# LayerNorm sums added on VectorE with one ones-product each, and four uncentred up pairs corrected at their eviction, in a hybrid transformer layer on eight cores

## Chip, cores and metric

One Trainium2 chip, all eight cores, one program. Each core computes 128 of the 1024 tokens (and two halo tokens ahead of them, 130 in all) with a full copy of the weights in HBM; the cores exchange nothing. The metric is the device time in microseconds of the slowest core. Every shape below is partitions x elements per partition.

## Reference

The layer, cut to the part that matters here (fp32 throughout, D = 1024):

```python
x = _layer_norm(ALPHA * x + mixer(x), g0, b0)
x = _layer_norm(ALPHA * x + cross_attention(x, mem), g1, b1)
a, g = split(x @ w_up)               # 2 x 2816 columns
a = causal_conv3(a) + conv_b
x = _layer_norm(ALPHA * x + (gelu(a) * g) @ w_down, g2, b2)

def _layer_norm(x, g, b):
    mu = mean(x); var = mean((x - mu) ** 2)
    return (x - mu) * rsqrt(var + 1e-5) * g + b
```

## The kernel before

Activations are held transposed: channels on the 128 partitions, eight groups `k` of them, 130 tokens along the free axis. A weight matrix is worked through in *pairs*: one pair is two blocks of 128 output channels (`f` = 0, 1), each with eight matmuls over `k` (16 fp32 matmuls, 1 MB of weights). The stages that follow one another on TensorE around the change are: `km` (memory keys), `wo` (mixer output, 4 pairs), `vm` (memory values, 3 pairs in a split format of 48 matmuls), `xq` (cross-attention queries, 4 pairs), the cross-attention itself, `xo` (its output, 4 pairs), `up` (22 pairs: one block of `a`, one of `g` each) and `down` (4 pairs).

The order on each engine is written out by hand, in one instruction stream per engine, and semaphores tie the streams together. Pair outputs go to PSUM banks; `up` pairs take banks 4, 5, 6, 7 in turn, so pair `up` i waits (`wait_banks`) until VectorE has emptied `up` i - 4. Weights come by DMAs on SP's queue into 14 buffers (`RAW`); a load is issued when the pair that used the buffer before is done, 12 to 14 pairs ahead of its use in `xo` and `up`.

LayerNorm 0 lies in the `vm` stage, LayerNorm 1 between `xo` and `up`. Because channels are on partitions, the sum over channels is a matmul with a matrix `ONES` filled with 1/1024: `pe_sums` multiplies the eight groups of the row sum `rt` (RT) into bank 0 and so has the mean on every partition; `dve_ln_begin` subtracts it from `rt` in place (VectorE); ScalarE squares (SQ); `pe_variance` multiplies the eight groups of squares into bank 1; `dve_ln_end` and `act_ln_sqrt` make rstd in `LNT`; then VectorE, GpSimd and ScalarE write the normalised `xf` (XF), whose halo columns `dve_ln_mask` masks.

Two `up` pairs do not wait for `xf` (`UNSCALED = 2`). `pe_unscaled_pair` runs them on `cg` (CG): the centred rows times the gain g, 130 columns, and a 131st column with the bias b. Their product lacks only the factor rstd per token, which VectorE puts in when it empties them (`if i < UNSCALED`): the 131st column's product is copied to `MX`, and a row is `(product * rstd + bias product) * ONEM`, `ONEM` being the halo mask. An ordinary `up` pair is emptied by three convolution steps (CV), GELU on ScalarE (GL), and one product (HP). From the third pair on VectorE also splits an earlier HP (`dve_hp_split`, HPL). Ahead of the first ordinary pair `pe_turn_residual` transposes `xf` for the residual.

`chain(...)` lets VectorE wait on its own semaphore until an instruction has finished, before one that reads its result.

Of the kernel before, what the change touches and what calls it, by code (L numbers as in the profile page):

```python
# [21 lines left out]
ALU = mybir.AluOpType  # L22
ACT = mybir.ActivationFunctionType
# [228 lines left out]
def hybrid_layer(nc, xT, x_own, memT, w_slots, w_ff, b_ff, b_cols, su_bias, valid_u, valid_k, fox_halo_mask,  # L252
                 ca_mask, ca_halo_mask, halo_on, g_row, b_row, back_count, lam_re, lam_im, log_dt, b_re, b_im, c_re, c_im,
                 ssm_d, rel, rel_halo, conv, ln_cols, cum_scratch, out):
    with ExitStack() as ctx:
# [80 lines left out]
        WDL = {b: at(f"WDL{b}", RAW_KB[b], 2048, F32R) for b in sorted({HOME[q // 2] for q in DOWN_PIECES})}  # L336
        CG, ONEM = at("CG", 35.5, KD * (OWN + 1)), at("ONEM", 61.25, OWN)
        CV, GL = at("CV", 62, 2 * QN), at("GL", 63, 2 * QN)
# [16 lines left out]
        rt, sq, xf, qx, mgd, xres = (v3(t, KD, OWN) for t in (RT, SQ, XF, QX, MGD, XRES))  # L355
        cg = v3(CG, KD, OWN + 1)
        ktf, ktc, vf, vc = v3(KTF, PAIRS, S), v3(KTC, PAIRS, CAK), v3(VF, 8, HALF), v3(VC, 6, HALF)
# [15 lines left out]
        def raw_piece(q):  # L373
# [39 lines left out]
        dv = sem("dve_chain")  # L413
        lns = [{n: sem(f"ln{k}_{n}") for n in ("mean", "centred", "squared", "var", "veps", "sqrt", "rstd",
                                               "normed0", "normed", "scaled0",
                                               "scaled", "masked")} for k in range(2)]
# [103 lines left out]
        def pe_unscaled_pair(pe, m):  # L520

            dst = pair_out(m, OWN + 1)
            wait_banks(pe, m)
            wait_loaded(pe, m)
            for f in range(2):
                for k in range(KD):
                    if f == 0 and k % 4 == 0:
                        pe.wait_ge(*((lns[1]["squared"] if k else lns[1]["centred"]), 3))
                    w = raw_piece(PAIR_PIECE[m][k // 4])
                    c0 = k % 4 * 256 + f * P  # L530
                    mm = pe.matmul(dst[:, f, :], w[:, c0:c0 + P], cg[:, k, :], start=(k == 0), stop=(k == KD - 1))  # L531
            mm.then_inc(pair_done, 1)
# [382 lines left out]

        def pe_sums(pe, dst, src, w, ready, done):

            for k in range(KD):
                if k % 2 == 0:
                    pe.wait_ge(*ready(k // 2))  # L920
                mm = pe.matmul(dst[:, 0:w], ONES[:, :], src[:, k, :], start=(k == 0), stop=(k == KD - 1))
            mm.then_inc(done, 1)

        halves_of = lambda h: slice(4 * h, 4 * h + 4)

        def pe_variance(pe, which, x2, w):
            ln = lns[which]
            for k in range(KD):
                if k % 4 == 0:
                    pe.wait_ge(ln["squared"], k // 4 + 1)  # L930
                mm = pe.matmul(bank(1)[:, 0:w], ONES[:, :], x2[:, k, :], start=(k == 0), stop=(k == KD - 1))
            mm.then_inc(ln["var"], 1)

        def pe_ln(pe, which, x, x2, w, ready):
            pe_sums(pe, bank(0), x, w, ready, lns[which]["mean"])
            pe_variance(pe, which, x2, w)

# [26 lines left out]

        def dve_ln_gain(dve):

            dve.wait_ge(lns[1]["centred"], 1)
            for k in range(4):
                cp = dve.tensor_scalar(cg[:, k, 0:OWN], rt[:, k, :], ln_col(1, 0, k), None, ALU.mult)
            cp.then_inc(lns[1]["centred"], 1)  # L970

        def ln_col(which, c, k):
# [20 lines left out]
        def act_ln_gain(act):  # L993

            for k in range(4, KD):
                cp = act.activation(cg[:, k, 0:OWN], rt[:, k, :], ACT.Copy, scale=ln_col(1, 0, k))
            cp.then_inc(lns[1]["squared"], 1)

# [358 lines left out]
        def _(act):  # L1357
# [144 lines left out]
            act.wait_ge(xa["out"], XH_HEADS)  # L1502
            act.activation(cg[:, :, OWN], LNC[:, 3 * KD:4 * KD], ACT.Copy)
            act_ln_begin(act, 1, rt, sq, OWN)
            act_ln_gain(act)
            act_ln_sqrt(act, 1, OWN)
            act_ln_scale(act, 1, rt, xf, OWN)
            for i, m in enumerate(STAGE_PAIRS["up"]):
                if i == 2:
# [17 lines left out]
        def _(pe):  # L1527
# [127 lines left out]
        def _(dve):  # L1655
# [223 lines left out]
            def after_pair(m):  # L1879
# [87 lines left out]
            dve_ln_begin(dve, 1, rt, OWN)  # L1967
            dve_ln_gain(dve)
            dve_ln_end(dve, 1, rt, xf, OWN, chain)
            dve_ln_mask(dve)  # L1970
            for i, m in enumerate(STAGE_PAIRS["up"]):
# [5 lines left out]
                if i < UNSCALED:  # L1977
                    ps = pair_out(m, OWN + 1)
                    row, gate = LNT[:, 0:OWN], LNT[:, (2 * i + 1) * OWN:(2 * i + 1) * OWN + QN]
                    rstd = LNT[:, 2 * OWN:3 * OWN]  # L1980
                    shift = MX[:, 2 * i:2 * i + 2]
# [3 lines left out]
                    chain(STT(row, row, shift[:, 0:1], ONEM[:, :], ALU.add, ALU.mult))  # L1985
                for n in range(3):
# [124 lines left out]
```

## Time and profile before

| | us |
|---|---|
| median of 3 runs | 612.67 (612.5 to 613.63) |
| profiled execution, span of its slowest core (core 4) | 610.5 |
| spans of the eight cores | 607.4 to 610.5 |
| TensorE busy on core 4 | 592.5 |
| VectorE busy | 326.8 |
| ScalarE busy | 202.2 |
| GpSimd busy | 92.9 |

The span runs from the first to the last instruction on the core. The time of the profiled execution is given as this span only; it is 2.2 us below the median of the timed runs, and 2.0 to 3.1 us below the single ones. Times in the rows below are from the start of the span.

### The profile page before, as it was taken

What the parts mean: (1) busy time and instruction counts of PE and PEld (TensorE: products, weight loads), DVE (VectorE), ACT (ScalarE), POOL (GpSimd) and SP (SyncE); (2) the same over time, 40 slices, a digit from 0 to 9 for tenths busy, and PEclk for the clock granted to TensorE, in tenths of its full rate; (3) what the DMA queues carried; (4) which work ended last, traced back from release to release, by engine and by line L of the source; (5) the groups of instructions that cost most, each with busy time, mean ns of one, the idle gap of its engine ahead of it and who ended that gap; (6) DMA issues with size and microseconds to landing.
All of it is one profiled execution on the core that took longest, in us unless ns stands there. A gap on an engine that the chain in (4) does not pass through costs nothing.

```text
span 610.5 us, 11896 instructions; the slowest of 8 cores (607.4 to 610.5 us)
## 1 busy us (share of the span) xinstructions
PE 592.5 (97%) x4963; PEld 558.1 (91%) x4963; DVE 326.8 (54%) x892; ACT 202.2 (33%) x406; POOL 92.9 (15%) x160
## 2 busy tenths in 40 slices
PE   6999999999999999999999999999999999999994
PEld 6989887799999999987888989999999999999994
DVE  3789992465767664124641535440513174446894
ACT  3728314212122211233552634331424042113670
POOL 3300000000044466302320620000101010000000
PEclk7999999999999999999999999999999999999998
DMA  7812213010110223699995855999484988999201
GB/s 215 248 56 88 71 31 107 1 70 3 70 52 19 105 74 143 166 301 324 319 355 180 288 200 162 304 341 358 156 280 159 298 290 281 285 305 297 76 1 34
DMA packets 19610, 108.56 MB, mean 178 GB/s; under 512 B 3346, under 2 KB 4914, under 8 KB 8420
## 3 DMA queue, kind: packets, MB, share of 16 engines
q1 hardware_dynamic: 15408, 97.01, 47.8%
q0 software_dynamic: 3568, 10.73, 6.3%
q8 instruction: 39, 0.64, 0.4%
q10 hardware_dynamic: 580, 0.06, 0.1%
q14 instruction: 15, 0.12, 0.1%
HBM read 107.23 MB, written 0.56 MB: 177 GB/s over the span
## 4 chain that ended last, share of the span: by engine, by line
PE 91%; DVE 3%; DMA 2%; ACT 2%; SPq 1%; issue 1%; DVEq 0%
PE PS L516 32%; PE PS L592 17%; PE PS L600 13%; PE PS L1615 8%; PE PS L1133 5%; PE PS L787 2%; PE PS L801 2%; DMA RAW<-in_w_slots 2%; PE PS L634 1%; PE PS L849 1%; PE PS L575 1%; PE PS L531 1%; PE PS L671 1%; PE PS L684 1%; PE PS L853 1%; PE PS L1092 1%
## 5 line engine op out<-in xcount | busy, mean ns | idle before, releaser
L516 PE MATMUL PS<-XF,RAW 128*128 128x130 f32 (+1 forms) x768 | 86.3, 275 | 0.0
L516 PEld LDWEIGHTS PS<-XF,RAW 128*128 128x128 f32 x768 | 86.0, 191 | 0.2 <-issue 0.2
L592 PE MATMUL PS<-WH,XH 128*128 128x256 f32 x280 | 80.3, 287 | 0.0
L592 PE MATMUL PS<-WL,XH 128*128 128x256 f32 x280 | 78.6, 281 | 0.0
L592 PE MATMUL PS<-WH,XL 128*128 128x256 f32 x280 | 78.5, 281 | 0.0
L516 PE MATMUL PS<-XRES,RAW 128*128 128x130 f32 x512 | 60.0, 276 | 0.0
L516 PEld LDWEIGHTS PS<-XRES,RAW 128*128 128x128 f32 x512 | 58.3, 190 | 1.2 <-issue 1.0
L592 PEld LDWEIGHTS PS<-WH,XH 128*128 128x128 f32 x280 | 52.7, 188 | 2.3 <-ACT VC L613 0.4
L592 PEld LDWEIGHTS PS<-WL,XH 128*128 128x128 f32 x280 | 52.8, 188 | 0.0
L592 PEld LDWEIGHTS PS<-WH,XL 128*128 128x128 f32 x280 | 52.7, 188 | 0.0
L600 PE MATMUL PS<-XH,WH 128*128 128x512 f32 (+1 forms) x128 | 46.6, 364 | 0.0
L600 PE MATMUL PS<-XH,WL 128*128 128x512 f32 (+1 forms) x128 | 46.0, 360 | 0.0
L600 PE MATMUL PS<-XL,WH 128*128 128x512 f32 (+1 forms) x128 | 46.0, 359 | 0.0
L895 DVE CUSTOM_DVE_ANT_0 SB<-PS,MB 128x1024 f32<-128x1024 f32 (+1 forms) x16 | 16.4, 1025 | 32.6 <-PE PS L787 17.2
L495 DVE TENSOR_TENSOR WKL<-RAW,WKH 128x1024 fp32r<-128x1024 f32 x16 | 18.9, 1221 | 17.5 <-ACT WKH L488 17.5
L600 PEld LDWEIGHTS PS<-XH,WH 128*128 128x128 f32 x128 | 24.1, 188 | 3.3
L600 PEld LDWEIGHTS PS<-XH,WL 128*128 128x128 f32 x128 | 24.1, 188 | 2.8
L600 PEld LDWEIGHTS PS<-XL,WH 128*128 128x128 f32 x128 | 24.1, 188 | 2.7
L735 POOL TENSOR_TENSOR YG<-T 128x130 f32<-128x130 f32 x16 | 7.7, 480 | 122.7 <-DVE T L700 122.6
L1171 DVE TENSOR_TENSOR WDL<-RAW,WDH 128x1024 fp32r<-128x1024 f32 (+1 forms) x24 | 25.8, 1129 | 0.0
L1512 ACT ACTIVATE GL<-CV 128x128 f32<-128x128 f32 x22 | 6.8, 310 | 56.8 <-DVE CV L1991 56.8
L1133 PE MATMUL PS<-WDH,HPH 128*128 128x256 f32 x88 | 25.0, 284 | 0.0
(378 smaller groups left out, 1252.9 us busy)
## 6 DMA issues: line engine op xcount, KB each, us to landing
RAW<-in_w_slots SPq DMA_DIRECT2D x87, 1024.0 KB, 6.7
XRAW<-in_xT SPq DMA_DIRECT2D x8, 513.0 KB, 8.4
MB<-cum_scratch POOLq DMA_DIRECT2D x8, 512.0 KB, 15.7
MB<-in_rel POOLq DMA_DIRECT2D x8, 320.0 KB, 5.6
RAW<-in_w_slots SPq DMA_DIRECT2D x8, 128.0 KB, 10.7
MRAW<-in_memT POOLq DMA_DIRECT2D x1, 1024.0 KB, 16.2
XRES<-in_x_own POOLq DMA_DIRECT2D x1, 520.0 KB, 4.7
GROW<-in_g_row POOLq DMA_DIRECT2D x1, 512.0 KB, 9.6
```

The lines of the kernel that those rows point to most:

```text
L495: dve.tensor_tensor(WKL[HOME[n]][:, c], RAWS[HOME[n]][:, c], WKH[i % 2][:, c].bitcast(F32), ALU.subtract).then_inc(mem_lo, 1)
L516: mm = pe.matmul(dst[:, f, t], w[:, c0:c0 + P], x[:, k, t], start=(k == 0), stop=(k == nk - 1))
L592: mm = pe.matmul(dst[:, 0:256], x_[:, k, p0:p0 + P], w_(q)[:, w], start=(k == 0 and x_ is xh and w_ is wh), stop=(k == KD - 1 and x_ is xl ...
L600: mm = pe.matmul(dst[:, 0:n], w_(q)[:, w], x_[:, k, p0:p0 + n], start=(k == 0 and i == 0), stop=(k == KD - 1 and i == 2))
L735: pool.tensor_tensor(YG[:, g:g + OWN], t4(0), t4(1), ALU.add).then_inc(yadd, 1)
L787: mm = pe.matmul(PS[:, c0:c0 + w], q[r, p, HALO:OWN], keys[r, p, k0 + c:k0 + c + w], start=True, stop=(kind != "fox" or not last))
L801: mm = pe.transpose(turn_bank(u, g)[:, i * P:(i + 1) * P], src[:, col:col + P], IDN[:, :])
L895: dve.tensor_tensor_reduce(prob_tile(u)[:, 0:n], PS[:, c0:c0 + n], bias, 1.0, LOWEST, ALU.add, ALU.max, MX[:, b:b + 1]).then_inc(s_sum, 1)
L1133: mm = pe.matmul(dst, hp_tile(x, k), w, start=(k == 0 and i == 0), stop=(k == FF_TILES - 1 and i == 2))
L1171: dve.tensor_tensor(WDL[HOME[q // 2]][:, c0:c0 + w], raw_piece(q)[:, 0:w], WDH[d % WD_RING][:, 0:w].bitcast(F32), ALU.subtract).then_inc(w ...
L1512: act.activation(GL[:, i % 2 * QN:(i % 2 + 1) * QN], CV[:, i % 2 * QN:(i % 2 + 1) * QN], ACT.Gelu_apprx_tanh).then_inc(gelu_done, 1)
L1615: mm = pe.matmul(dst[:, f, :], a, b, start=(k == 0 and t == 0), stop=(k == KD - 1 and t == 2))
```

## The change

Three parts. (1) In both LayerNorms VectorE adds up the eight groups of `rt` as the pairs of `wo` and `xo` come (`dve_ln_add`), and the eight groups of squares with one reduction (`dve_ln_add_squares`), so that `pe_mean` and `pe_variance` are one matmul with `ONES` each instead of eight. (2) The `up` pairs that run without `xf` are four instead of two, and they run on `rt * g` *before* the mean is subtracted. ScalarE writes `cg` pair by pair during `xo` (`act_ln_gain`; group 7 is VectorE's), and a 132nd column holds -g, whose product times mean and rstd takes the mean out again at the eviction (two more operations on VectorE for each of these pairs). (3) TensorE's order changes: the mean's matmul stands after `up` 0, the variance's after `up` 1, the transposes of the residual after `up` 3.

```diff
-UNSCALED = 2
+UNSCALED = 4
@@ pe_unscaled_pair
-            dst = pair_out(m, OWN + 1)
+            dst = pair_out(m, OWN + 2)
...
-                    if f == 0 and k % 4 == 0:
-                        pe.wait_ge(*((lns[1]["squared"] if k else lns[1]["centred"]), 3))
+                    if f == 0 and k % 2 == 0:
+                        pe.wait_ge(gained, k // 2 + 1)
+                    if f == 0 and k == KD - 1:
+                        pe.wait_ge(lns[1]["added"], 1)
@@ in place of pe_sums and pe_variance over eight groups
+        def pe_mean(pe, which, w):
+            pe.wait_ge(lns[which]["added"], which + 1)
+            pe.matmul(bank(0)[:, 0:w], ONES[:, :], LNT[:, 0:w], start=True, stop=True).then_inc(lns[which]["mean"], 1)
+        def pe_variance(pe, which, w):
+            pe.wait_ge(lns[which]["added"], which + 2)
+            pe.matmul(bank(1)[:, 0:w], ONES[:, :], LNT[:, 3 * OWN:3 * OWN + w], start=True,
+                      stop=True).then_inc(lns[which]["var"], 1)
+        def dve_ln_add(dve, which, x, j, chain):
+            acc = LNT[:, 0:2 * OWN].rearrange("p (f n) -> p f n", f=2)
+            if j:
+                chain(dve.tensor_tensor(acc, x[:, 0:2, :] if j == 1 else acc, x[:, 2 * j:2 * j + 2, :], ALU.add))
+            if j == 3:
+                dve.tensor_tensor(LNT[:, 0:OWN], LNT[:, 0:OWN], LNT[:, OWN:2 * OWN],
+                                  ALU.add).then_inc(lns[which]["added"], 1)
+        def dve_ln_add_squares(dve, which, x2):
+            dve.wait_ge(lns[which]["squared"], 2)
+            dve.reduce_sum(LNT[:, 3 * OWN:4 * OWN], x2.rearrange("p k t -> p t k"),
+                           AXX).then_inc(lns[which]["added"], 1)
@@ act_ln_gain, now ahead of act_ln_begin
-            for k in range(4, KD):
-                cp = act.activation(cg[:, k, 0:OWN], rt[:, k, :], ACT.Copy, scale=ln_col(1, 0, k))
+            act.activation(cg[:, :, OWN], LNC[:, 3 * KD:4 * KD], ACT.Copy)
+            act.activation(cg[:, :, OWN + 1], LNC[:, 2 * KD:3 * KD], ACT.Copy, scale=-1.0)
+            for j, m in enumerate(STAGE_PAIRS["xo"]):
+                act.wait_ge(*emptied(m))
+                for k in range(2 * j, min(2 * j + 2, KD - 1)):
+                    cp = act.activation(cg[:, k, 0:OWN], rt[:, k, :], ACT.Copy, scale=ln_col(1, 0, k))
+                cp.then_inc(gained, 1)
@@ eviction of an unscaled pair on VectorE
-                    row, gate = LNT[:, 0:OWN], LNT[:, (2 * i + 1) * OWN:(2 * i + 1) * OWN + QN]
+                    row, gate = LNT[:, 0:OWN], LNT[:, OWN:OWN + QN]
+                    rstd, mean = LNT[:, 2 * OWN:3 * OWN], LNT[:, 3 * OWN:4 * OWN]
+                    if i == 0:
+                        chain(TT(mean, rstd, bank(0)[:, 0:OWN], ALU.mult))
...
-                    dve.tensor_copy(shift.unsqueeze(2), ps[:, :, OWN:OWN + 1])
+                    chain(dve.tensor_copy(shift, ps[:, :, OWN:OWN + 2]))
                     TT(gate, ps[:, 1, HALO:OWN], rstd[:, HALO:OWN], ALU.mult)
                     chain(TT(row, ps[:, 0, 0:OWN], rstd, ALU.mult))
+                    STT(gate, mean[:, HALO:OWN], shift[:, 1, 1:2], gate, ALU.mult, ALU.add)
+                    chain(STT(row, mean, shift[:, 0, 1:2], row, ALU.mult, ALU.add))
```

`dve_ln_gain`, VectorE's four CG products after the centring, is gone; `dve_ln_add` and, for the last pair, one CG product stand behind each eviction of `wo` and `xo`.

TensorE's stream from the last `xo` pair on, before (RT and SQ are the row sums and squares, RAW_n the weight buffers, IDN the identity):

```order
L516 MATMUL PS<-OXP,RAW_108 128x130 x16
L921 MATMUL PS<-RT,ONES 128x130 x8
L931 MATMUL PS<-SQ,ONES 128x130 x8
L531 MATMUL PS<-CG,RAW_114 128x131 x16
L531 MATMUL PS<-CG,RAW_115 128x131 x16
L1108 MATMUL PS<-IDN,XF 128x128 x8
L516 MATMUL PS<-XF,RAW_116 128x130 x8
L516 MATMUL PS<-XF,RAW_116 128x128 x8
```

And the same stretch now, to the first pair on `xf`:

```order
L518 MATMUL PS<-OXP,RAW_108 128x130 x16
L535 MATMUL PS<-CG,RAW_114 128x132 x16
L925 MATMUL PS<-LNT,ONES 128x130
L535 MATMUL PS<-CG,RAW_115 128x132 x16
L930 MATMUL PS<-LNT,ONES 128x130
L535 MATMUL PS<-CG,RAW_116 128x132 x16
L535 MATMUL PS<-CG,RAW_117 128x132 x16
L1115 MATMUL PS<-IDN,XF 128x128 x8
L518 MATMUL PS<-XF,RAW_109 128x130 x8
```

The LayerNorm's matmuls stood ahead of the first `up` pair; they now stand behind the first and the second, and the transposes moved behind the fourth. VectorE's stream where it turns to the first `up` pair, before:

```order
L1017 TENSOR_SCALAR XF<-XF,DC 128x4x2 [waits ln1_scaled]
L1982 COPY MX<-PS 128x2 [waits pair_done]
L1983 TENSOR_TENSOR LNT<-PS,LNT 128x128
L1984 TENSOR_TENSOR LNT<-PS,LNT 128x130
L1985 SCALAR_TENSOR_TENSOR LNT<-LNT,MX,ONEM 128x130 [waits dve_chain]
L1989 TENSOR_SCALAR CV<-LNT,CONV 128x128 [waits dve_chain]
L1991 SCALAR_TENSOR_TENSOR CV<-LNT,CONV,CV 128x128 [waits conv_step] x2
L1998 SCALAR_TENSOR_TENSOR HP<-LNT,MX,GL 128x128 [waits gelu_done]
```

And now (the first row of L1999 is for the first pair only, the others come four times):

```order
L1024 TENSOR_SCALAR XF<-XF,DC 128x4x2 [waits ln1_scaled]
L1999 TENSOR_TENSOR LNT<-LNT,PS 128x130 [waits pair_done]
L2001 COPY MX<-PS 128x4 [waits dve_chain]
L2002 TENSOR_TENSOR LNT<-PS,LNT 128x128 [waits dve_chain]
L2003 TENSOR_TENSOR LNT<-PS,LNT 128x130
L2004 SCALAR_TENSOR_TENSOR LNT<-LNT,MX 128x128 [waits dve_chain]
L2005 SCALAR_TENSOR_TENSOR LNT<-LNT,MX 128x130
L2006 SCALAR_TENSOR_TENSOR LNT<-LNT,MX,ONEM 128x130 [waits dve_chain]
L2010 TENSOR_SCALAR CV<-LNT,CONV 128x128 [waits dve_chain]
L2012 SCALAR_TENSOR_TENSOR CV<-LNT,CONV,CV 128x128 [waits conv_step] x2
L2019 SCALAR_TENSOR_TENSOR HP<-LNT,MX,GL 128x128 [waits gelu_done]
```

Ahead of the convolution there are two more products with MX and two more waits of VectorE on itself, for four pairs instead of two.

## Rows read from the trace of the kernel before

**Rows 1.** The page of core 4: busy time and share of each engine.

```profile
PE 592.5 (97%) x4963; PEld 558.1 (91%) x4963; DVE 326.8 (54%) x892; ACT 202.2 (33%) x406; POOL 92.9 (15%) x160
```

**Rows 2.** The chain that ended last, in order of time: start, us, what.

```profile
425.64 1.79 PE PS L921 x16
427.43 5.75 PE PS L1615 x48
433.19 1.79 PE PS L931 x16
...
485.92 1.80 PE PS L921 x16
...
489.16 2.06 PE PS L931 x16
491.22 7.20 PE PS L531 x64
498.42 0.87 PE PS L1108 x8
499.30 71.53 PE PS L516 x640
```

**Rows 3.** VectorE in LayerNorm 0, by time: start, us, instruction, idle before.

```profile
428.69 2.36 DVE L495 TENSOR_TENSOR WKL<-RAW,WKH 128x1024 fp32r<-128x1024 f32 x2
```

**Rows 4.** ScalarE's squares in LayerNorm 0 and in LayerNorm 1, by time.

```profile
429.59 1.15 ACT L990 ACTIVATE SQ<-RT 128x520 f32<-128x520 f32 x2
...
488.48 1.24 ACT L990 ACTIVATE SQ<-RT 128x520 f32<-128x520 f32 x2 [14.70 <-DVE RT L942]
```

**Rows 5.** VectorE from LayerNorm 1 into the up pairs, by time.

```profile
487.75 1.30 DVE L942 TENSOR_TENSOR RT<-RT,PS 128x520 f32<-128x520 f32 x2 [1.36 <-PE PS L921]
...
491.26 0.29 DVE L950 TENSOR_SCALAR LNT<-PS 128x130 f32<-128x130 f32 x1 [1.42 <-PE PS L931]
...
497.79 0.15 DVE L1982 COPY MX<-PS 128x2 f32<-128x2 f32 x1
...
500.33 0.35 DVE L1998 SCALAR_TENSOR_TENSOR HP<-LNT,MX,GL 128x128 f32<-128x128 f32 x1 [0.38 <-ACT GL L1512]
500.61 0.15 DVE L1982 COPY MX<-PS 128x2 f32<-128x2 f32 x1
500.68 0.28 DVE L1983 TENSOR_TENSOR LNT<-PS,LNT 128x128 f32<-128x128 f32 x1
...
505.24 0.28 DVE L1149 TENSOR_TENSOR HPL<-HP,HPH 128x128 fp32r<-128x128 f32 x1
```

**Rows 6.** Groups of VectorE's instructions by shape: busy us, mean ns of one.

```profile
L652 DVE TENSOR_REDUCE R<-GT 128x14 f32<-128x224 f32 x32 | 10.9, 381 | 0.6
...
L1704 DVE TENSOR_TENSOR SP<-PRM 128x16 f32<-128x16 f32 x8 | 1.5, 187 | 0.3
...
L1706 DVE TENSOR_TENSOR SP<-SP 128x16 f32<-128x16 f32 x8 | 1.4, 175 | 0.3
```

**Rows 7.** TensorE's idle times near the start, cores 3 and 5.

```profile
8.33 1.10 PE L551 MATMUL PS<-WH,XH 128*128 128x256 f32 x7 [1.73 <-ACT XH L1369]
...
12.41 1.09 PE L551 MATMUL PS<-WH,XH 128*128 128x256 f32 x7 [1.78 <-ACT XH L1369]
```

**Rows 8.** Stretches 5 to 15 us and 484 to 494 us, cores 3 and 5; columns named in each first line.

```profile
core 3: us, PE busy (x) PEld busy (x) DVE busy (x) ACT busy (x) POOL busy (x), PEclk, DMA share, GB/s
5.00:15.00 10.00, 8.00 (x49) 7.51 (x48) 5.10 (x10) 5.40 (x12) 0.90 (x4) 0.83 0.91 293
484.00:494.00 10.00, 8.54 (x76) 8.35 (x75) 6.93 (x17) 3.44 (x9) 1.71 (x1) 1.00 0.97 328
...
core 5: us, PE busy (x) PEld busy (x) DVE busy (x) ACT busy (x) POOL busy (x), PEclk, DMA share, GB/s
5.00:15.00 10.00, 7.09 (x52) 6.60 (x51) 5.04 (x9) 5.65 (x12) 0.90 (x4) 1.00 0.94 287
```

**Rows 9.** DMA issues from 500 to 520 us: count, KB each, us to landing.

```profile
RAW<-in_w_slots SPq DMA_DIRECT2D x5, 1024.0 KB, 5.7
```

More of the change, by code:

```diff
@@ L336, in hybrid_layer @@
         WDL = {b: at(f"WDL{b}", RAW_KB[b], 2048, F32R) for b in sorted({HOME[q // 2] for q in DOWN_PIECES})}
[L337 removed]
+        CG, ONEM = at("CG", 35.5, KD * (OWN + 2)), at("ONEM", 61.25, OWN)
         CV, GL = at("CV", 62, 2 * QN), at("GL", 63, 2 * QN)
@@ L355, in hybrid_layer @@
         rt, sq, xf, qx, mgd, xres = (v3(t, KD, OWN) for t in (RT, SQ, XF, QX, MGD, XRES))
-        cg = v3(CG, KD, OWN + 1)
+        cg = v3(CG, KD, OWN + 2)
         ktf, ktc, vf, vc = v3(KTF, PAIRS, S), v3(KTC, PAIRS, CAK), v3(VF, 8, HALF), v3(VC, 6, HALF)
@@ L413, in hybrid_layer @@
         dv = sem("dve_chain")
-        lns = [{n: sem(f"ln{k}_{n}") for n in ("mean", "centred", "squared", "var", "veps", "sqrt", "rstd",
+        lns = [{n: sem(f"ln{k}_{n}") for n in ("added", "mean", "centred", "squared", "var", "veps", "sqrt", "rstd",
                                                "normed0", "normed", "scaled0",
-                                               "scaled", "masked")} for k in range(2)]
+                                               "scaled")} for k in range(2)]
+        lns[1]["masked"] = sem("ln1_masked")
         ln3 = {n: sem("ln3_" + n) for n in ("params", "turned", "copied", "stats", "step", "sqrt",
@@ L421, in hybrid_layer @@
         conv_step, gelu_done = sem("conv_step"), sem("gelu_done")
+        gained = sem("ln1_gained")
         out_stored = sem("out_stored")
@@ L913, in dve_normalise @@
             dve.tensor_scalar(x, x, MX[:, 6 + b:7 + b], None, ALU.mult).then_inc(p_ready, 1)
[L916 to L922, printed above, removed]
-        halves_of = lambda h: slice(4 * h, 4 * h + 4)
[L926 to L936, printed above, removed]
+        halves_of = lambda h: slice(4 * h, 4 * h + 4)
+        def pe_mean(pe, which, w):
[16 more added lines that the diff above has]
+                           AXX).then_inc(lns[which]["added"], 1)
         def dve_ln_begin(dve, which, x, w):
@@ L963, in dve_ln_end @@
             sc.then_inc(ln["scaled0"], 1)
[L965 to L970, printed above, removed]
         def ln_col(which, c, k):
@@ L1502, in _ @@
             act.wait_ge(xa["out"], XH_HEADS)
-            act.activation(cg[:, :, OWN], LNC[:, 3 * KD:4 * KD], ACT.Copy)
+            act_ln_gain(act)
             act_ln_begin(act, 1, rt, sq, OWN)
-            act_ln_gain(act)
             act_ln_sqrt(act, 1, OWN)
@@ L1508, in _ @@
             for i, m in enumerate(STAGE_PAIRS["up"]):
-                if i == 2:
+                if i == UNSCALED:
                     act_residual(act)
@@ L1625, in _ @@
                 if j == 0:
-                    pe_sums(pe, bank(0), rt, OWN, lambda i: emptied(PAIR0["wo"] + i), lns[0]["mean"])
+                    pe_mean(pe, 0, OWN)
                 elif j == 1:
-                    pe_variance(pe, 0, sq, OWN)
+                    pe_variance(pe, 0, OWN)
             for m in STAGE_PAIRS["xq"]:
@@ L1641, in _ @@
                 pe_pair(pe, m, oxp, lambda i: (xa["out"], 2 * i + 2))
-            pe_ln(pe, 1, rt, sq, OWN, lambda i: emptied(PAIR0["xo"] + i))
             for i, m in enumerate(STAGE_PAIRS["up"]):
-                if i == 2:
+                if i == 1:
+                    pe_mean(pe, 1, OWN)
+                elif i == 2:
+                    pe_variance(pe, 1, OWN)
+                if i == UNSCALED:
                     pe_turn_residual(pe)
@@ L1910, in after_pair @@
                     STT(rt[:, two, :], xres[:, two, :], DOUBLED * ALPHA, ps, ALU.mult, ALU.add).then_inc(pr_dve, 1)
+                    dve.wait_ge(*emptied(m))
+                    dve_ln_add(dve, 0, rt, j, chain)
                 else:
                     STT(rt[:, two, :], xf[:, two, :], ALPHA, ps, ALU.mult, ALU.add).then_inc(pr_dve, 1)
+                    dve.wait_ge(*emptied(m))
+                    if j == 3:
+                        TS(cg[:, KD - 1, 0:OWN], rt[:, KD - 1, :], ln_col(1, 0, KD - 1), None,
+                           ALU.mult).then_inc(lns[1]["added"], 1)
+                    dve_ln_add(dve, 1, rt, j, chain)
             def halo_queries(kind, q):
@@ L1953, in _ @@
                     dve_kv_split(dve, 6)
+                    dve_ln_add_squares(dve, 0, sq)
                 elif j == 1:
@@ L1967, in _ @@
             dve_ln_begin(dve, 1, rt, OWN)
-            dve_ln_gain(dve)
+            dve_ln_add_squares(dve, 1, sq)
             dve_ln_end(dve, 1, rt, xf, OWN, chain)
@@ L1977, in _ @@
                 if i < UNSCALED:
-                    ps = pair_out(m, OWN + 1)
-                    row, gate = LNT[:, 0:OWN], LNT[:, (2 * i + 1) * OWN:(2 * i + 1) * OWN + QN]
-                    rstd = LNT[:, 2 * OWN:3 * OWN]
-                    shift = MX[:, 2 * i:2 * i + 2]
-                    dve.tensor_copy(shift.unsqueeze(2), ps[:, :, OWN:OWN + 1])
+                    ps = pair_out(m, OWN + 2)
+                    row, gate = LNT[:, 0:OWN], LNT[:, OWN:OWN + QN]
+                    rstd, mean = LNT[:, 2 * OWN:3 * OWN], LNT[:, 3 * OWN:4 * OWN]
+                    if i == 0:
+                        chain(TT(mean, rstd, bank(0)[:, 0:OWN], ALU.mult))
+                    shift = MX[:, 4 * (i % 2):4 * (i % 2) + 4].rearrange("p (f c) -> p f c", f=2)
+                    chain(dve.tensor_copy(shift, ps[:, :, OWN:OWN + 2]))
                     TT(gate, ps[:, 1, HALO:OWN], rstd[:, HALO:OWN], ALU.mult)
                     chain(TT(row, ps[:, 0, 0:OWN], rstd, ALU.mult))
-                    chain(STT(row, row, shift[:, 0:1], ONEM[:, :], ALU.add, ALU.mult))
+                    STT(gate, mean[:, HALO:OWN], shift[:, 1, 1:2], gate, ALU.mult, ALU.add)
+                    chain(STT(row, mean, shift[:, 0, 1:2], row, ALU.mult, ALU.add))
+                    chain(STT(row, row, shift[:, 0, 0:1], ONEM[:, :], ALU.add, ALU.mult))
                 for n in range(3):
@@ L1997, in _ @@
                 if i < UNSCALED:
-                    STT(hp[:, i, :], gate, shift[:, 1:2], gl, ALU.add, ALU.mult).then_inc(pr_dve, 1)
+                    STT(hp[:, i, :], gate, shift[:, 1, 0:1], gl, ALU.add, ALU.mult).then_inc(pr_dve, 1)
                 else:
```

1 line of the change is left out of this document (removed).

## The prediction

> **What bounds the kernel now.** The page comes first: TensorE is busy for 97% of the span of core 4, VectorE for 54%, ScalarE for 33% [rows 1]. A time saved on TensorE counts unless something else makes it wait, so the chain of waits comes next. In both LayerNorms it lies on TensorE. In LayerNorm 0 it goes ones-products (1.79 us), a memory-value pair (5.75), ones-products (1.79), with no gap [rows 2]. In LayerNorm 1 the first group of products runs from 485.92 to 487.72, the second only from 489.16 (1.44 us of wait, for the centring and the squares), and takes 2.06 instead of 1.79 [rows 2]. Then come the two pairs on centred rows (7.20 for 64 records), the transposes (0.87) and twenty ordinary pairs, 71.53 us, 3.58 each, without a gap [rows 2]. Last I read VectorE and ScalarE by time in the two LayerNorms, since they decide how early TensorE may go on. The weights don't: a load lands 5.7 us after its issue [rows 9], and it is issued 12 to 14 pairs of 3.58 us ahead.
>
> **What TensorE does less and more.** Eight products cost 1.79, so one costs 0.224. Four groups of eight become four of one: 28 x 0.224 = 6.27 us less, 3.13 in each LayerNorm. In LayerNorm 1 the 1.44 of wait and the 0.27 of slow start can go too, because `up` 0 and `up` 1 now lie where TensorE stood. A pair with 131 columns takes 3.60, an ordinary one 3.58 [rows 2]; I take 3.62 with 132 columns, so 2 x 0.02 + 2 x 0.04 = 0.12 more. If nothing else were in the way the change would bring 3.13 + 3.13 + 1.71 - 0.12 = 7.85 us. Two places take part of it back.
>
> **LayerNorm 0.** The mean is ready 1.57 us sooner and `vm` 1 ends at 425.64 + 0.22 + 5.75 = 431.6. The variance then needs the squares and VectorE's reduction of them. ScalarE's squares do not come sooner: they stand behind a weight split and a table load and end at 429.59 + 1.15 = 430.74 [rows 4]. VectorE's own weight split took 2.36 and started right behind the centring [rows 3], so it is done before that. The reduction of 1040 elements is in no row. The nearest is a reduction of 224 elements in 381 ns [rows 6]; at one element in 1.04 ns (which leaves 0.15 for the start) 1040 take 1.24. Bounds: 1.2, and 2.3 if it goes at half that rate, as it reads with a step of 130 elements. The nearest rows for steps are products of 16 elements, 187 ns with inputs 17 apart and 175 with inputs side by side [rows 6]; half rate would have added 17 ns, so they lean to the fast end without settling it. I take 1.24. The variance's product starts at 430.74 + 0.03 + 1.24 + 0.04 = 432.05, 0.43 after the pair's end, and being a single one it shows its fill, 0.16 more. So LayerNorm 0 gives 3.13 - 0.6 = 2.5 us. What follows the variance (rstd and the first half of `xf`) lies behind `vm` 2 as before.
>
> **LayerNorm 1.** I count from the end of the last `xo` pair, 485.92. TensorE: `up` 0 needs the CG groups. ScalarE was idle for 14.70 us before its squares [rows 4], so its seven copies and two columns are hidden. Only groups 6 and 7 come after the last `xo` eviction: that eviction and one copy on either engine, each under 0.65 (half of two 520-wide operations, 1.24 and 1.30 [rows 4, 5]), so by 1.3 at the latest, and they are wanted 6 x 0.224 = 1.3 and 1.6 us into the pair. VectorE's sums are at most four operations under 0.65 in a pair's 3.58. All this costs nothing while that cover holds; gone, the price is their own length, under 1 us. So TensorE does four pairs, two products and the transposes without a stop: 4 x 3.62 + 0.45 + 0.87 = 15.8. Then `up` 4 wants bank 4, which `up` 0 holds until VectorE has emptied it.
>
> VectorE: the mean is there at 3.85. The centring (1.30 for two halves [rows 5]) and the squares (1.24, starting 0.73 after it [rows 4, 5]) end at 5.86, the reduction at 7.13, before `up` 1 ends at 7.47; the variance is there at 7.70. From that point VectorE took 497.79 - 491.26 = 6.53 until its first eviction [rows 5], as its work there does not change: 14.26. The product of mean and rstd, about 0.3 (130 elements; the 128-wide product took 0.28 [rows 5]), makes it 14.57. An eviction took 500.33 + 0.35 - 497.79 = 2.89, from one to the next 2.82 [rows 5]. Added: a wait behind the copy (0.15 long, after which the next started at 0.07: 0.12 more), one product of 0.28 and one of 0.35 + 0.04 with its wait, 0.79 together. The first eviction therefore ends at 14.57 + 3.68 = 18.25. **TensorE waits 2.45 us ahead of `up` 4**, where it did not wait before. After that the two engines go side by side: an eviction each 3.61 us, or 3.8 with the split (0.28 [rows 5], 0.2 of it not overlapped) from the third on, against a pair of 3.58. The fourth ends at 14.57 + 3.61 + 3.61 + 3.81 + 3.68 = 29.28; `up` 7 starts then and ends at 33.05. Before, `up` 7 ended at 499.30 - 485.92 + 6 x 3.58 = 34.84. So LayerNorm 1 gives 1.8 us of its 4.7.
>
> **The clock.** A wait of TensorE can cost more than its length. Near the start core 3 was idle for 1.73 us and core 5 for 1.78 [rows 7]. The granted clock of core 5 stayed at 1.00 from 5 to 15 us, that of core 3 came to 0.83 [rows 8]: it fell from 2.4 to 1.2 GHz for part of that stretch, 10 x (1 - 0.83) = 1.7 us of full-speed time lost. In LayerNorm 1 the 1.44 us of wait left core 3's clock at 1.00 [rows 8]. The new wait of 2.45 is beyond both, so I let the clock fall ahead of `up` 4 on the slowest core. It costs 0 if all the low time lies in the wait, 1.7 if none does; I take 1.4, and 0.2 comes back since the later evictions then no longer hold TensorE: 1.2.
>
> **Sum.** 2.5 + 1.8 - 1.2 = 3.1 us. The profiled execution would come to a span of 610.5 - 3.1 = 607.4. It lay 2.2 us below the median; that distance stays as it is, so 612.67 - 3.1 = **609.6 us**. From no change, about 0.2% (1.2 us) can be told, by the spread of the three runs.
>
> **Rivals.** *The clock holds.* The same wait without a fall: 2.5 + 1.8 = 4.3, 608.4 us. For it: core 5 kept its clock over 1.78 us, only 0.7 less. Against: core 3. The Trainium skill, "TensorE: Matmul & The Clock Gate", section "Why this matters for your kernels", advises against pauses over about 3 us between bursts; by it this wait would cost no clock, which core 3's row does not bear out.
>
> *The reduction runs at half rate.* It then takes 2.3 instead of 1.24. LayerNorm 0 loses the whole 1.08; in LayerNorm 1 it ends at 8.2 instead of 7.13, TensorE waits after `up` 1 and all behind it shifts by 0.9. 3.1 - 2.0 = 1.1 us, 611.6 us. For it: the step; against: the 16-element rows. The Trainium skill, "SBUF — State Buffer", section on the DMA port swizzle, says that accesses pay when each one falls into another 16-byte line, as all of this reduction's do; the 12 ns between the two rows [rows 6] are less than that would be at half rate.
>
> *Slower, through the evictions.* VectorE's work on one unscaled pair sets the pace of `up` 4 to 7, so each microsecond that it is longer than 3.6 counts four times. At 4.4 us the whole gain of 3.1 is gone, and with 4.8 us the kernel takes 612.67 - 3.1 + 4 x 1.2 = 614.4. That would need the added operations to cost 2.0 instead of 0.79, for example if ScalarE's GELU came late in each. Against: GELU cost the eviction 0.38 of idle [rows 5], and ScalarE has little to do there.
>
> *It does not do what it says*: VectorE's or ScalarE's part of CG is late and `up` 0 waits as the ones-products did; with 1.5 us of that, 611.1. Nothing in the rows speaks for it.
>
> **Chances.** Forecast 0.48 (own range 608.9 to 610.4); clock holds 0.24; reduction at half rate 0.14; CG late or the like 0.09; slower 0.05. The range takes in the clock's bound below and the slow reduction above: 607.4 to 611.8, the low end for an eviction pace 0.25 shorter than mine. Faster by over 0.2% needs less than 611.4: all of the first two, half of the slow reductions and most of the late CG, 0.87; within 0.2% 0.08; slower 0.05.
>
> **What would show it.** Ones-products: 8 records of TensorE instead of 64. LayerNorm 0: a wait of 0.4 to 0.6 ahead of the variance's product, none ahead of the queries. No wait from the last `xo` pair to the transposes; then about 2.5 us, ended by the HP product of `up` 0, next to nothing for `up` 5 and 6, and `up` 7 about 0.2 or none. A reduction of 1.2 us. A granted clock under 1.00 right behind the wait, on most cores. VectorE about 3.6 us from one HP to the next. I am wrong if the wait is under 1.5 us (a faster rstd chain), or if the reduction shows 2 us or more.

## The result, and the profile after

The changed kernel is faster, by less than forecast: the ratio to the kernel before is 0.9968, 95% interval 0.9958 to 0.9979, so 2.0 us less (1.3 to 2.6) on 612.67. The 3.1 us of the forecast lie outside that interval, and 610.7 us lies above the forecast's own range (608.9 to 610.4), though inside the wide one. Each kernel ran 20 times; four executions of each, in which some cores were granted a lower clock and which took over 630 us, are left out, and so are such executions of the experiments below. The profiled execution has a span of 608.7 us (core 7) against 610.5, the eight cores lie between 605.0 and 608.7.

The spans of the cores differ by the start of the kernel: up to the first `wo` pair they take 402.2 to 405.4 us before and 402.5 to 404.7 after, with nothing changed there (0.7 of the 1.8 us between the two spans is that start: 405.4 on core 4 before, 404.7 on core 7 after). From `wo` to `down` the cores of one row below agree within 0.04 us, so this is where to compare. Every entry is from the first matmul of one stage to the first of the next, in us:

| kernel | `wo` to `xq` | `xq` to `xo` | `xo` to `up` 0 | `up` 0 to transposes | transposes to `down` | `wo` to `down` |
|---|---|---|---|---|---|---|
| before, all cores | 35.31 | 30.71 | 19.62 | 7.20 | 72.32 | 165.18 |
| after, cores 0, 2, 4 | 33.70 | 30.71 | 14.32 | 15.66 | 68.26 | 162.64 |
| after, cores 1, 3, 5, 6, 7 | 33.70 | 30.71 | 14.32 | 15.66 | 69.64 | 164.03 |

Three cores gain 2.5 us and five gain 1.15. In `wo` to `xq`, where LayerNorm 0 lies, 1.61 are gained; the last three stages together took 99.14 and take 98.24, or 99.62 on five cores.

What TensorE waits for between 400 and 530 us, core 7 after (line, its releaser: us in total, times, longest):

```profile
PE PS L518 <- DVE HP L2019: 2.6, 1, 2.6
PE PS L930 <- DVE LNT L945: 1.8, 2, 1.3
PE PS L1037 <- ACT QX L1459: 0.5, 1, 0.5
```

The first is the forecast wait ahead of `up` 4, 2.56 us. The second is TensorE waiting for the reduction of the squares (L945), 1.25 in LayerNorm 0 and 0.55 in LayerNorm 1, where 0.43 and none were forecast. The third was there before. A wait costs its length and 0.26 us more: the matmuls before it drain for 0.16, and the next group starts 0.10 late (in LayerNorm 1, 0.33 us behind the variance's product instead of the 0.23 of a run without this wait).

VectorE on core 7 in LayerNorm 0, by time (the rows of before are [rows 3]):

```profile
425.18 1.30 DVE L952 TENSOR_TENSOR RT<-RT,PS 128x520 f32<-128x520 f32 x2 [4.69 <-PE PS L925]
426.53 2.36 DVE L497 TENSOR_TENSOR WKL<-RAW,WKH 128x1024 fp32r<-128x1024 f32 x2
430.05 2.04 DVE L945 TENSOR_REDUCE LNT<-SQ 128x130 f32<-128x1040 f32 x1 [1.16 <-ACT SQ L993]
432.67 0.29 DVE L960 TENSOR_SCALAR LNT<-PS 128x130 f32<-128x130 f32 x1 [0.58 <-PE PS L930]
```

The weight split is done before the squares, as forecast; the reduction then takes 2.04 us, not 1.24. The same engine and core from LayerNorm 1 on, against [rows 5]:

```profile
487.43 1.30 DVE L952 TENSOR_TENSOR RT<-RT,PS 128x520 f32<-128x520 f32 x2 [2.34 <-PE PS L925]
489.44 2.05 DVE L945 TENSOR_REDUCE LNT<-SQ 128x130 f32<-128x1040 f32 x1 [0.70 <-ACT SQ L993]
492.07 0.30 DVE L960 TENSOR_SCALAR LNT<-PS 128x130 f32<-128x130 f32 x1 [0.58 <-PE PS L930]
...
498.62 0.28 DVE L1999 TENSOR_TENSOR LNT<-LNT,PS 128x130 f32<-128x130 f32 x1
...
502.27 0.35 DVE L2019 SCALAR_TENSOR_TENSOR HP<-LNT,MX,GL 128x128 f32<-128x128 f32 x1 [0.38 <-ACT GL L1518]
...
505.87 0.35 DVE L2019 SCALAR_TENSOR_TENSOR HP<-LNT,MX,GL 128x128 f32<-128x128 f32 x1 [0.38 <-ACT GL L1518]
...
509.45 0.35 DVE L2019 SCALAR_TENSOR_TENSOR HP<-LNT,MX,GL 128x128 f32<-128x128 f32 x1 [0.38 <-ACT GL L1518]
...
513.25 0.35 DVE L2019 SCALAR_TENSOR_TENSOR HP<-LNT,MX,GL 128x128 f32<-128x128 f32 x1 [0.38 <-ACT GL L1518]
```

From the variance to the first eviction 492.07 to 498.62, 6.55 us (6.53 before); from one HP to the next 3.60, 3.58 and 3.80 (forecast 3.61, 3.61, 3.81). Only the reduction is off.

The granted clock around the wait ahead of `up` 4 (TensorE idle until 500.50 on core 4 and until 502.68 on core 7), on a core without and one with a fall:

```profile
core 4: us, PE busy (x) PEld busy (x) DVE busy (x) ACT busy (x) POOL busy (x), PEclk, DMA share, GB/s
497.95:500.45 2.50, 0.00 (x0) 0.00 (x0) 1.91 (x7) 0.31 (x1) 0.00 (x0) 1.00 1.05 354
500.55:504.15 3.60, 3.60 (x32) 3.60 (x33) 2.94 (x10) 0.51 (x2) 0.00 (x0) 1.00 0.97 355
...
core 7: us, PE busy (x) PEld busy (x) DVE busy (x) ACT busy (x) POOL busy (x), PEclk, DMA share, GB/s
500.15:502.65 2.50, 0.00 (x0) 0.00 (x0) 1.91 (x7) 0.31 (x1) 0.00 (x0) 1.00 1.01 305
502.70:503.40 0.70, 0.70 (x6) 0.70 (x7) 0.64 (x3) 0.00 (x0) 0.00 (x0) 1.00 0.86 316
503.60:506.80 3.20, 3.20 (x17) 3.20 (x16) 2.58 (x10) 0.51 (x2) 0.00 (x0) 0.50 0.92 320
507.00:510.00 3.00, 3.00 (x29) 3.00 (x28) 2.41 (x9) 0.51 (x2) 0.00 (x0) 1.00 0.00 0
```

On core 7 the clock was still at 2.4 GHz all through the wait and went to 1.2 GHz only 0.8 us after TensorE had started again (0.25 to 1.2 us after, on the five cores), so the whole of the low stretch falls on the matmuls of `up` 4. From the start of `up` 4 to that of `up` 5 core 7 takes 5.32 us, core 4 takes 3.68. The next three pairs take 10.73 on core 7 and 10.98 on core 4, where each still waits a little for an eviction. So 1.64 are lost and 0.25 come back: 1.39, the difference of the two rows of the table.

### The profile page after: what moved, and what is told of

It reads as the page before. It is cut to its first block, busy times and chain, and to the rows that moved or that the text cites. A ratio compares the mean times of both kernels' runs of the same rounds, so it can differ in the third digit from the quotient of the medians.

```text
span 608.7 us, 11818 instructions; the slowest of 8 cores (605.0 to 608.7 us)
## 1 busy us (share of the span) xinstructions
PE 588.6 (97%) x4907; PEld 554.2 (91%) x4907; DVE 338.0 (56%) x916; ACT 203.7 (33%) x410; POOL 92.9 (15%) x160
## 3 DMA queue, kind: packets, MB, share of 16 engines
q0 software_dynamic: 3568, 10.73, 6.6%
## 4 chain that ended last, share of the span: by engine, by line
PE 87%; issue 5%; DVE 3%; ACT 2%; DMA 1%; POOLq 0%; POOL 0%; DVEq 0%; SPq 0%
PE PS L518 29%; PE PS L596 17%; PE PS L604 13%; PE PS L1621 7%; PE PS L1140 5%; PE PS L555 4%; PE PS L791 2%; PE PS L805 2%; PE PS L638 1%; PE PS L853 1%; PE PS L579 1%; DMA RAW<-in_w_slots 1%; PE PS L675 1%; PE PS L688 1%; PE PS L857 1%
## 5 line engine op out<-in xcount | busy, mean ns | idle before, releaser
L518 PE MATMUL PS<-XF,RAW 128*128 128x130 f32 (+1 forms) x704 | 80.8, 278 | 2.6 <-DVE HP L2019 2.6
L518 PEld LDWEIGHTS PS<-XF,RAW 128*128 128x128 f32 x704 | 80.5, 194 | 3.0 <-DVE HP L2019 2.8
```

The costliest lines, as they stand in the source:

```text
L518: mm = pe.matmul(dst[:, f, t], w[:, c0:c0 + P], x[:, k, t], start=(k == 0), stop=(k == nk - 1))
```

## The experiments

The theory after this profile (A) has three parts: the miss is the reduction's rate, and that rate comes from its step of 130 elements; the 2.56 us wait is bank 4 and nothing else; the clock falls because of that wait. The stages of each experiment can be set against the table above. All edits are to the changed kernel.

**The reduction with its elements side by side.** It sums other elements than it should, and so leaves the true variance out.

```diff
-            dve.reduce_sum(LNT[:, 3 * OWN:4 * OWN], x2.rearrange("p k t -> p t k"),
+            dve.reduce_sum(LNT[:, 3 * OWN:4 * OWN], SQ[:, :].rearrange("p (t k) -> p t k", k=KD),
```

> Reads the squares of the reduction side by side (eight neighbouring elements per output) instead of with a step of 130; this sums the wrong elements, so the variances are not those of the tokens, and nothing else changes. Theory A (the step halves the reduction's rate): the 1040-element reduction falls from 2.05 to about 1.24 us, the wait ahead of LayerNorm 0's variance from 1.25 to about 0.45, that ahead of LayerNorm 1's from 0.55 to none; from the first wo pair to the first query pair 33.70 becomes 32.9 us, and from the first up pair to the residual's transposes 15.66 becomes about 15.1. Rival B (a reduction of this size is this slow whatever its step, for example per output element): it stays at 2.05 and all stages stay.

The reduction's row among VectorE's groups, and TensorE's waits:

```profile
L945 DVE TENSOR_REDUCE LNT<-SQ 128x130 f32<-128x1040 f32 x2 | 2.5, 1236 | 1.9 <-ACT SQ L993 1.9
```

```profile
PE PS L518 <- DVE HP L2019: 2.6, 1, 2.6
PE PS L1037 <- ACT QX L1459: 0.5, 1, 0.5
PE PS L930 <- DVE LNT L945: 0.4, 1, 0.4
```

1236 ns, against 2047 with the step: the forecast's 1.24 was right for 1040 elements and wrong for their order. `wo` to `xq` is 32.88 us, `up` 0 to the transposes 14.85 (0.81 less, where about 0.55 was expected: the wait's extra 0.26 goes with it), `wo` to `down` 161.01 on the four cores whose clock did not fall (162.3 to 162.4 on the others). Theory A holds, rival B falls. Its one time, 609.48 us, is 2.8 below the 612.28 of the kernel before on that chip; the forecast, in which this term had its right size, was 3.1.

**How the step costs.** VectorE's added work, behind the last rows of the output, reads 256 elements of a table:

```diff
+            S_, out_ = GROW[:, :], lambda t: LNT[:, 0:t]
+            for b in (1, 2, 3, 4):
+                v_ = S_[:, 0:256 * b].rearrange("p (t k b) -> p t k b", t=4, b=b)[:, :, :, 0]
+                chain(dve.reduce_sum(out_(4), v_, AXX))
+            for t in (8, 16, 32):
+                v_ = S_[:, 0:256].rearrange("p (k b) -> p b k", b=t)
+                chain(dve.reduce_sum(out_(t), v_, AXX))
+            v3_ = lambda a: a.rearrange("p (t k) -> p t k", k=8)
+            step = lambda b: S_[:, 0:8 * b].rearrange("p (k b) -> p b k", k=8)[:, 0:32, :]
+            for v_ in (v3_(S_[:, 0:256]), step(127), step(128)):
+                chain(dve.reduce_sum(out_(32), v_, AXX))
+            o_ = v3_(CV[:, 0:256])
+            for v_ in (v3_(S_[:, 0:256]), step(127), step(128)):
+                chain(TT(o_, v_, v3_(BROW[:, 0:256]), ALU.add))
+                chain(TS(o_, v_, 2.0, None, ALU.mult))
```

> Behind the last rows VectorE does ten reductions and six elementwise operations on 256 elements whose result nobody uses, with input steps of 1, 2, 3, 4 elements (4 outputs), 8, 16, 32 (8, 16, 32 outputs), and 1, 127, 128 (32 outputs); the end of the span is later by them. The full-rate time of a 256-element reduction is 0.42 us. If every step over one 16-byte line (4 elements) costs what the reduction over 130 shows, (2.05 - 1.24) / 1040 = 0.78 ns more per element, steps from 4 or 8 on take 0.62 us and smaller ones 0.42. Rival (only the banks' own period matters): 128 differs from 127, and small steps cost nothing. Elementwise: 0.42 with a step of 1, 0.6 with 127 or 128 if it is the read and not the reduction.

Core 1 by time; the reductions have steps of 1, 2, 3, 4, 8, 16, 32, then 1, 127, 128 elements:

```profile
607.27 0.41 DVE L2039 TENSOR_REDUCE LNT<-GROW 128x4 f32<-128x256 f32 x1
607.71 0.42 DVE L2039 TENSOR_REDUCE LNT<-GROW 128x4 f32<-128x256 f32 x1
608.17 0.49 DVE L2039 TENSOR_REDUCE LNT<-GROW 128x4 f32<-128x256 f32 x1
608.69 0.60 DVE L2039 TENSOR_REDUCE LNT<-GROW 128x4 f32<-128x256 f32 x1
609.32 0.61 DVE L2042 TENSOR_REDUCE LNT<-GROW 128x8 f32<-128x256 f32 x1
609.96 0.58 DVE L2042 TENSOR_REDUCE LNT<-GROW 128x16 f32<-128x256 f32 x1
610.58 0.58 DVE L2042 TENSOR_REDUCE LNT<-GROW 128x32 f32<-128x256 f32 x1
611.19 0.42 DVE L2046 TENSOR_REDUCE LNT<-GROW 128x32 f32<-128x256 f32 x1
611.64 0.61 DVE L2046 TENSOR_REDUCE LNT<-GROW 128x32 f32<-128x256 f32 x1
612.29 0.58 DVE L2046 TENSOR_REDUCE LNT<-GROW 128x32 f32<-128x256 f32 x1
...
612.90 0.43 DVE L2049 TENSOR_TENSOR CV<-GROW,BROW 128x256 f32<-128x256 f32 x1
613.36 0.29 DVE L2050 TENSOR_SCALAR CV<-GROW 128x256 f32<-128x256 f32 x1
613.69 0.61 DVE L2049 TENSOR_TENSOR CV<-GROW,BROW 128x256 f32<-128x256 f32 x1
614.33 0.39 DVE L2050 TENSOR_SCALAR CV<-GROW 128x256 f32<-128x256 f32 x1
```

A step of 2 costs nothing, 3 costs a part, from 4 on the whole is paid and no step costs more: 0.58 to 0.61 instead of 0.41 to 0.42, on every core within 0.01. Elementwise operations pay as well (0.43 to 0.61 and 0.29 to 0.39 with a step of 127), so it is the read, not the reduction. The second of these adds only 0.09 us, half of what the others add; the expectation had 0.6 for both. A step of 128 costs no more than one of 127, so the rival falls. The Trainium skill, "SBUF — State Buffer", section on the DMA port swizzle, says that accesses have full bandwidth only with two or more hits in each 16-byte line. With elements of 4 bytes a step of 2 leaves two hits in a line and a step of 4 leaves one, so these rows agree. The same note lets fp32 stride 4 elements for free; here a step of 4 pays in full (0.60 us).

**Sums in place of the reduction.**

```diff
+            acc = LNT[:, 0:2 * OWN].rearrange("p (f n) -> p f n", f=2)
+            dve.wait_ge(lns[which]["squared"], 1)
+            chain(dve.tensor_tensor(acc, x2[:, 0:2, :], x2[:, 2:4, :], ALU.add))
             dve.wait_ge(lns[which]["squared"], 2)
-            dve.reduce_sum(LNT[:, 3 * OWN:4 * OWN], x2.rearrange("p k t -> p t k"),
-                           AXX).then_inc(lns[which]["added"], 1)
+            chain(dve.tensor_tensor(acc, acc, x2[:, 4:6, :], ALU.add))
+            chain(dve.tensor_tensor(acc, acc, x2[:, 6:8, :], ALU.add))
+            dve.tensor_tensor(LNT[:, 3 * OWN:4 * OWN], LNT[:, 0:OWN], LNT[:, OWN:2 * OWN],
+                              ALU.add).then_inc(lns[which]["added"], 1)
```

> The reduction of the squares is replaced by four ordinary sums (260, 260, 260 and 130 wide), the first of them before the second half of the squares is there. Theory A: 1.2 us instead of 2.05 between the last square and the sum in both LayerNorms; 0.8 us less up to the first query pair, 0.5 to 0.7 less from the first up pair to down; time 1.4 us below the changed kernel, ratio to the kernel before 0.9945. Rival B (sums with a wait on each cost as much as the reduction): no change, 0.9968. The wait ahead of up 4 stays at 2.4 to 2.6 us and the clock still falls on some cores.

Ratio 0.9947 (0.9932 to 0.9961), from three executions of this kernel. Stages 32.94, 30.71, 14.32, 14.90 and 68.25 (69.64 on four cores): 161.12 us from `wo` to `down` without a fall, 1.5 less than the changed kernel. The right sum costs what the reduction in order costs, within 0.1 us, and rival B falls here too.

**A fifth bank for the pairs.**

```diff
-        return 4 + (m - PAIR0["up"]) % 4
+        return (4, 5, 6, 7, 1)[(m - PAIR0["up"]) % 5]
```

> up and down pairs take five PSUM banks in turn (bank 1, free once VectorE has read the variance, is the fifth), the reduction stays as it is. Theory A (the wait ahead of up 4 is bank 4, held by the eviction of up 0, and the clock falls because of that wait): the 2.57 us wait is gone, at most 0.3 us is left at a later pair, the clock stays at 1.00 on all cores; up to down 2.3 to 2.6 us less on every core and 1.4 more on those whose clock fell; time about 3.5 us below the changed kernel, ratio to before about 0.991. Rival C (VectorE sets the pace here, so that the wait only moves to up 5 and up 6): the waits come to 2 us in total behind up 4 and the time stays.

TensorE's waits, core 0, and the clock there from 495 to 510 us:

```profile
PE PS L930 <- DVE LNT L945: 1.8, 2, 1.3
PE PS L1037 <- ACT QX L1459: 0.5, 1, 0.5
```

```profile
495.00:510.00 15.00, 15.00 (x136) 15.00 (x135) 12.66 (x40) 3.76 (x8) 1.70 (x1) 1.00 1.00 352
```

Ratio 0.9910 (0.9897 to 0.9923). The wait is gone and not moved; transposes to `down` takes 65.17 on all eight cores, 3.09 less than 68.26 and 4.47 less than 69.64: the wait (2.57), what it costs beyond its length (0.26) and the small waits ahead of `up` 5 to 7 (0.25). Rival C falls.

**The wait filled.**

```diff
                     pe_turn_residual(pe)
+                    for _ in range(10):
+                        pe.matmul(bank(1)[:, 0:P], ONES[:, :], ONES[:, :], start=True, stop=True)
```

> Ten idle products of ONES with itself stand in the wait ahead of up 4 (2.2 us of TensorE in a wait of 2.57), with no other change. Theory A (the clock falls because TensorE stands still there): no low clock on any core between the wo and the down stages, first transposes to down 68.26 us on all eight cores instead of 69.64 on five of them; the time of the slowest core 0.7 to 1.4 us below the changed kernel, ratio to before 0.995. Rival D (the clock falls for another reason, or the fall costs nothing): low stretches and 69.64 stay on about half of the cores, ratio 0.997.

```profile
PE PS L930 <- DVE LNT L945: 1.8, 2, 1.3
PE PS L1037 <- ACT QX L1459: 0.5, 1, 0.5
PE PS L518 <- DVE HP L2021: 0.3, 1, 0.3
```

On core 4 only 0.3 us of standstill is left, `up` 4 starts no sooner, and transposes to `down` is 68.25 on all eight cores, no core at 1.2 GHz there. So the fall is the standstill's, and rival D falls. The ratio is 0.9963 (0.9950 to 0.9976), where 0.995 was expected. I ran it once more, beside the unaltered changed kernel:

> The changed kernel once more, unaltered, for a comparison on one chip with the filled wait. Every stage as in its first profile: 33.70, 30.71, 14.32 and 15.66 us, then 68.25 or, on about half of the cores, 69.64; ratio to the kernel before 0.9968 within 0.001.

> The filled wait once more, next to the changed kernel. Its stages were shown to be free of the clock's fall; the question is what that is worth in the time of the slowest core. Theory A (the slowest core is often one whose clock fell): 0.7 to 1.2 us below the changed kernel on this chip. Rival E (the slowest core is chosen by the start of the kernel, where cores differ by 4 to 5 us up to the wo stage, so that a fall of 1.4 us seldom decides): 0.5 us or less.

The filled wait came to 0.9962 (0.9947 to 0.9977). The changed kernel took 624 us or more in all of its eight executions on that chip, so there is nothing to compare with; up to the transposes its stages were the expected ones (33.70, 30.71, 14.32, 15.66), and the clock fell behind the wait on three cores of eight. Against its 0.9968 of before, the two filled runs are 0.3 us better, which is what rival E expects, but with intervals that allow from nothing to over 1 us. That the fall costs 1.4 us on a core that has it is shown; what it costs in the timed runs is not settled. The profiles speak against rival E, though: in each of the five that kept the wait unfilled (the changed kernel, the two experiments on the sum, the steps, and the eight products below) the slowest core was one whose clock had fallen, and with 1.39 us taken off every such core the slowest would have ended 1.2 to 1.4 us sooner. Five executions are few, and the timed runs don't confirm it.

**Three pairs instead of four.**

```diff
-UNSCALED = 4
+UNSCALED = 3
```

> Three instead of four up pairs run on uncentred rows. Theory A (the wait is set by when VectorE comes to its first eviction, not by the number of such pairs): the wait of 2.6 us ahead of up 4 goes, and one of 2.8 to 2.9 comes ahead of the transposes, which want the normalised rows; the clock falls on some cores there too; first up pair to down 84 us without a fall, within 0.5 of the changed kernel's 83.9. Rival (the two added operations on the fourth pair cost TensorE their time): 1 us or more less.

```profile
PE PS L1115 <- DVE XF L1024: 3.1, 1, 3.1
PE PS L930 <- DVE LNT L945: 1.8, 2, 1.3
PE PS L1037 <- ACT QX L1459: 0.5, 1, 0.5
```

The wait moved ahead of the transposes (3.1 us, 0.2 longer than expected). `up` 0 to `down` is 84.15 us on the two cores without a fall, against 83.92, and 85.6 to 87.0 on the six with one. Its one time is 612.22 us, against 612.42 for the kernel before on that chip. The rival falls: with one corrected eviction less nothing is gained. The number of uncentred pairs only chooses between a wait for the normalised rows and a wait for bank 4.

**Eight products for LayerNorm 0's variance.**

```diff
+            if which == 0:
+                for k in range(KD):
+                    if k % 4 == 0:
+                        pe.wait_ge(lns[0]["squared"], k // 4 + 1)
+                    mm = pe.matmul(bank(1)[:, 0:w], ONES[:, :], sq[:, k, :], start=(k == 0), stop=(k == KD - 1))
+                mm.then_inc(lns[0]["var"], 1)
+                return
...
-                    dve_ln_add_squares(dve, 0, sq)
```

> LayerNorm 0 alone goes back to eight products for its variance, and its reduction is gone; all else is the changed kernel. Theory A (the single variance product of LayerNorm 0 only exchanges products for a wait on the reduction): no wait ahead of it, 1.79 us of products, first wo to first query pair 33.7 us as in the changed kernel. Rival (the single product is worth its 1.57 us): 35.3 us as before the change.

`wo` to `xq` is 33.75 us, against 33.70: in LayerNorm 0 the single variance product is worth 0.05 us, since TensorE exchanged 1.57 us of products for a wait of 1.25 and the 0.26 that a wait adds. The 1.6 gained there are the mean's.

**Sums and fifth bank together.** The four sums and the five banks, both edits as above.

> The four sums in place of the reduction and the five banks together. Theory A (both costs are real and lie one behind the other): first wo pair to first query pair 32.94 us, first up pair to the transposes 14.90, transposes to down 65.2, no low clock, so from wo to down about 158.1 us against 165.18 before; time 7 us below the kernel before, ratio about 0.9885. Rival (they hide each other): no better than the five banks alone, 0.991.

```profile
PE PS L930 <- DVE LNT L950: 0.5, 1, 0.5
PE PS L1042 <- ACT QX L1464: 0.5, 1, 0.5
```

Ratio 0.9874 (0.9856 to 0.9891), 605.26 us against 612.42 on the same chip: 7.2 us, better than both kernels. `wo` to `down` is 158.06 on all eight cores, without a fall. Of 7.85 us that TensorE could have saved by the forecast's first sum, 7.12 are had; 0.50 is LayerNorm 0's wait, and 0.26 what that wait adds.

## Why the prediction missed

*What bounds the kernel, what TensorE saves*: right. Without the other waits 7.12 + 0.50 + 0.26 come to 7.88, forecast 7.85.

*LayerNorm 0, failed in one term*: the reduction, taken at 1.24 us, took 2.05, since it reads with a step of 130 elements. The forecast had named 2 us or more as a sign of being wrong. It had bounded the term by 2.3, and the choice between the ends went by the 16-element products of [rows 6], with inputs 17 apart: 187 ns against 175, less than the 17 that a half rate would add. That row could not decide. The line below it multiplies 16 elements of the same table, 17 apart as well, and took only 5 ns more than the one side by side:

```profile
L1705 DVE TENSOR_TENSOR SP<-PRM 128x16 f32<-128x16 f32 x8 | 1.4, 180 | 0.0
```

At the 0.7 ns per element of the 256-element runs, (0.60 - 0.42) / 256, 16 elements would cost 11 ns, and the mean of a single operation on 16 elements side by side (TENSOR_SCALAR on SP) is 174 ns on core 0 and 185 on core 3 of the changed kernel. So LayerNorm 0 gave 1.61 instead of 2.5, and 2.43 with the reduction in order. The rest is the 0.26 that a wait adds, of which the forecast had 0.16.

*LayerNorm 1, the same term*: the reduction's end moved behind `up` 1, TensorE waited 0.55, and with the 0.26 everything behind it came 0.81 later. It gave 99.14 - 98.24 = 0.90 instead of 1.8, and 1.73 with the reduction in order (99.14 - 14.32 - 14.85 - 68.24). Everything else there held: 6.55 for 6.53, evictions every 3.60 for 3.61, a wait of 2.56 for 2.45, CG in time.

*The clock*: the mechanism held, and the slowest core of the profile is one that had the fall, as forecast. The forecast had put the loss between 0 (low time all in the wait) and 1.7 us (none of it), took 1.4, and let 0.2 come back. None of the low time lay in the wait: 1.64 were lost and 0.25 came back, 1.39 for 1.2. It came on five cores of eight here and on 22 of 48 in all, where the forecast wrote of most cores.

*The sum*: 4.3 less 1.2 was forecast. The stages give 2.54 without the fall and 1.15 with it, and with the reduction in order 4.17 and 2.77. The two reductions thus cost 1.63 us, more than the 1.1 by which the time missed. The rival that had this mechanism, at half rate, stood at 0.14 and gave 1.1 us in all. That is what the stages show on a core with the fall, in part by luck: its rate was too low (2.3 us for 2.05) and its clock too cheap. The timed runs gave 2.0 (1.3 to 2.6). Why they gave more than the 1.15 of a core with the fall stays open; which core is slowest hangs on the start of the kernel too, where the cores differ by 2 to 5 us.

## What to carry to other kernels

Before a reduction over a strided view is taken at the rate of one that reads side by side, measure one of some hundred elements, or carry both bounds into the sum: here the step cost 0.7 to 0.8 ns per element from 4 fp32 elements on, and the means of 16-element rows scatter by as much as that makes on them (11 ns). When a stage keeps going on work that needs a late correction, ask which PSUM bank the uncorrected results hold until then: here one more bank in the turn brought 3.6 us by the ratios (3.1 by the stages, 4.5 where the clock had fallen), as much as the change and its faster sums together (3.2 by the ratios). And a saving on the busiest engine can turn wholly into a wait, as the seven products of LayerNorm 0's variance did.

## What the hardware showed beyond that

A standstill of TensorE brought the clock down on some cores and not on others, with the same program: 0 of 8 after 1.46 us (before, LayerNorm 1), 22 of 48 after 2.56 us (the changed kernel in both of its profiles and the four experiments that kept that wait unfilled), 6 of 8 after 3.12 us. After the 2.56 us the fall came late: on 19 of the 22 cores 0.1 to 1.2 us after TensorE had started again, on the other three 0.2 to 0.3 us before that, and there `up` 4 lost 0.1 us less. One core of the last of these runs, with three pairs, stayed low for twice as long as the others and needed 165.77 us from `wo` to `down` instead of 164.5.
